# Filler matmuls of a gated-DeltaNet encoder: whole rows of three at one spot per inversion level, in place of single matmuls at three spots

### What does this kernel compute?

```python
def chunk_gated_delta_rule(q, k, v, g, beta):      # per head, forward and reverse
    ...
    lmat = jnp.where(strict, beta[..., :, None] * kk * decay, 0.0) + eye
    t_inv = lax.linalg.triangular_solve(lmat, jnp.broadcast_to(eye, lmat.shape),
                                        left_side=True, lower=True, unit_diagonal=True)
    u = jnp.einsum("bhnij,bhnjd->bhnid", t_inv, v * beta[..., None])
    ...
def token_mixing(x, w_in, ...):
    proj = jnp.einsum("btd,de->bte", x, w_in)
    qkv_dn, z, b_dn, a_dn, q_sw, k_sw, v_sw, gates = jnp.split(proj, offs, axis=-1)
    ...
def swiglu_ffn(x, w_gate_up, w_down):
    gu = jnp.einsum("btd,df->btf", x, w_gate_up)
    gate, up = jnp.split(gu, 2, axis=-1)
    return jnp.einsum("btf,fd->btd", jax.nn.silu(gate) * up, w_down)
```

### Which lines change?

A fill step is now a row of three matmuls and no longer one matmul. The spots A and B of every level are gone; what a level gives is issued at L, behind both NAh-by-Y products. Counted in matmuls, the levels of a head gave 5, 6, 6, 6, 6, 6 (35) and now give 6, 3, 6, 3, 6, 3 (27); T gives 6 in place of 0, and P3 9 in place of 7. E, F, S0 to S3, P1 and P2 give what they gave (3, 6, 6, 3, 3, 9, 3, 3). Every head but the last has 78 before and after. The last head gave 36 in its levels and 48 behind them, and has 36 (6 in each level) and 48 again, set out a little differently. The work is the same, in the same order of units.

```diff
-STEPS = [(p, k) for p, (kind, n, f) in enumerate(ORDER) for k in range(1 if f is None else 3 * KT)]
-SPOTS = tuple(f"{spot}{lev}" for lev in range(1, 7) for spot in "ABL") + (
-    "E", "T", "F", "S0", "S1", "S2", "S3", "P1", "P2", "P3")
-AHEAD = (6, 12)
-SHARE = dict(zip(SPOTS, (0, 2, 3, 1, 2, 3, 1, 2, 3, 1, 2, 3, 1, 2, 3, 1, 2, 3, 3, 0, 6, 6, 3, 3, 9, 3, 3, 7)))
-SHARE_LAST = dict(zip(SPOTS, (1, 2, 3, 1, 2, 3, 1, 2, 3, 1, 2, 3, 1, 2, 3, 1, 2, 3, 6, 6, 9, 4, 8, 6, 9, 0, 0, 0)))
+STEPS = [(p, k) for p, (kind, n, f) in enumerate(ORDER) for k in range(1 if f is None else KT)]
+SPOTS = ("L1", "L2", "L3", "L4", "L5", "L6", "E", "T", "F", "S0", "S1", "S2", "S3", "P1", "P2", "P3")
+AHEAD = (2, 4)
+SHARE = dict(zip(SPOTS, (2, 1, 2, 1, 2, 1, 1, 2, 2, 2, 1, 1, 3, 1, 1, 3)))
+SHARE_LAST = dict(zip(SPOTS, (2, 2, 2, 2, 2, 2, 2, 2, 3, 2, 2, 2, 3, 0, 0, 0)))
...
-                            row, part = divmod(k, 3)
-                            w = slice(row * P, (row + 1) * P)
-                            ins = mm(PS[:, bank, :], (wl if part == 1 else wh)[w_slot][:, w],
-                                     (xl if part == 2 else xh)[:, row, :], start=k == 0, stop=k == 3 * KT - 1)
-                            if k == 3 * KT - 1:
+                            w = slice(k * P, (k + 1) * P)
+                            ins = product(PS[:, bank, :], wh[w_slot][:, w], wl[w_slot][:, w], xh[:, k, :], xl[:, k, :],
+                                          k == 0, k == KT - 1)
+                            if k == KT - 1:
                                 ins.then_inc(unit_done, 1)
...
                     for lev in range(1, 7):
-                        fill(share(h, f"A{lev}"))
                         for r in range(2):
                             if lev == 1:
                                 pe.wait_ge(na_hi, n * 2 + r + 1)
...
                             ins.then_inc(v_mm[r], 1)
-                            fill(share(h, f"{'BL'[r]}{lev}"))
+                        fill(share(h, f"L{lev}"))
```

### What does the profiler show before the change?

How to read it: one execution, slowest core, us unless ns; L and a number is a source line. 1 busy time by engine, 2 the same in 40 slices (tenths; PEclk the granted TensorE clock), 3 DMA queues, 4 the chain that set the end, 5 groups by cost and what they waited for, 6 DMA issues and landing times.

```text
span 2355.3 us, 34310 instructions
## 1 busy us (share of the span) xinstructions
PE 2270.8 (96%) x13528; PEld 1825.0 (77%) x13528; DVE 1143.1 (49%) x1960; ACT 837.2 (36%) x2252; POOL 1147.3 (49%) x674
## 2 busy tenths in 40 slices
PE   8999999999999999999999999999899999999997
PEld 7877787777777788888777778778777777888885
DVE  4677787764444611110256777877644466111003
ACT  3554444466641211110046444444655402111100
POOL 5453333434337466666545443333343385666664
PEclk9999999999999999999999999999999999999998
DMA  4221111111124233223222211211111332323322
GB/s 151 75 78 46 50 55 46 55 42 50 52 73 150 72 99 99 92 97 99 92 99 74 72 52 41 55 54 46 51 46 54 108 111 96 94 94 99 116 90 81
DMA packets 53887, 182.65 MB, mean 78 GB/s; under 512 B 7520, under 2 KB 8160, under 8 KB 53728
## 3 DMA queue, kind: packets, MB, share of 16 engines
q1 hardware_dynamic: 48976, 167.01, 22.2%
q10 hardware_dynamic: 4752, 13.45, 1.6%
HBM read 169.94 MB, written 4.19 MB: 74 GB/s over the span
## 4 chain that ended last, share of the span: by engine, by line
PE 87%; DVE 8%; issue 2%; ACT 2%; DMA 1%; POOL 0%; DVEq 0%; SPq 0%; ACTq 0%; POOLq 0%
PE PS L583 19%; PE PS L585 18%; PE PS L584 18%; PE PS L751 12%; PE PS L840 2%; PE PS L829 2%; PE PS L954 2%; PE PS L1021 2%; PE PS L844 2%; PE PS L968 1%; PE PS L899 1%; PE PS L883 1%; PE PS L780 1%; PE PS L890 1%; PE PS L914 1%
## 5 line engine op out<-in xcount | busy, mean ns | idle before, releaser
L544 POOL TENSOR_SCALAR wh<-w_raw 128x1024 fp32r<-128x1024 f32 (+1 forms) x255 | 279.1, 1095 | 1019.2 <-DMA w_raw<-stream 1018.8
L547 POOL TENSOR_TENSOR wl<-w_raw,wh 128x1024 fp32r<-128x1024 f32 (+1 forms) x255 | 615.7, 2414 | 21.3
L583 PE MATMUL PS<-xh,wh 128*128 128x512 f32 x992 | 397.5, 401 | 8.9 <-issue 6.3
L585 PE MATMUL PS<-xl,wh 128*128 128x512 f32 x992 | 389.1, 392 | 0.0
L584 PE MATMUL PS<-xh,wl 128*128 128x512 f32 x992 | 388.5, 392 | 0.0
L583 PEld LDWEIGHTS PS<-xh,wh 128*128 128x128 f32 x992 | 187.5, 189 | 55.6 <-issue 12.8
L585 PEld LDWEIGHTS PS<-xl,wh 128*128 128x128 f32 x992 | 187.5, 189 | 40.5
L584 PEld LDWEIGHTS PS<-xh,wl 128*128 128x128 f32 x992 | 187.9, 189 | 36.9
L1990 DVE TENSOR_TENSOR hf<-sg,PS 128x512 f32<-128x512 f32 x44 | 30.3, 688 | 357.0 <-PE PS L585 357.0
L751 PE MATMUL PS<-xl,wh 128*128 128x512 f32 x448 | 201.8, 451 | 0.0
L1640 DVE SCALAR_TENSOR_TENSOR conv_acc<-PS,cw,conv_acc 128x510 f32<-128x510 f32 x192 | 143.9, 749 | 99.6 <-ACT conv_acc L1183 94.2
(11 more groups left out here) (287 smaller groups left out, 4844.2 us busy)
## 6 DMA issues: line engine op xcount, KB each, us to landing
w_raw<-stream SPq DMA_DIRECT2D x254, 512.0 KB, 3.4
w_raw_spare<-stream SPq DMA_DIRECT2D x46, 512.0 KB, 3.4
x<-x_in ACTq DMA_DIRECT2D x6, 512.0 KB, 7.5
qx<-qx SPq DMA_DIRECT2D x48, 64.0 KB, 2.0
raw<-raw SPq DMA_DIRECT2D x32, 64.0 KB, 2.0
ln_g<-ln_rows ACTq DMA_DIRECT2D x4, 512.0 KB, 4.3
ln_b<-ln_rows ACTq DMA_DIRECT2D x4, 512.0 KB, 5.2
x_park<-x ACTq DMA_DIRECT2D x4, 512.0 KB, 4.1
```

The lines of the kernel that those rows point to most:

```text
L544: nc.gpsimd.tensor_scalar(wh[s][:, w], w_raw[s][:, w], 1.0, 1.0, ALU.mult, ALU.mult).then_inc(w_hi_done, 1)
L547: nc.gpsimd.tensor_tensor(wl[s][:, w], w_raw[s][:, w], wh[s][:, w].bitcast(F32), ALU.subtract).then_inc(split_done, 1)
L583: mm(o, ah, bh, start=first, stop=False)
L585: return mm(o, ah, bl, start=False, stop=last)
```

### How fast was the old version?

| | |
|---|---|
| median of three runs | 2357.41 us (2357.09 to 2360.62) |
| the profiled execution | 2357.09 us, span 2355.3 us |
| granted TensorE clock, mean of the span | 0.989 of full speed |
| TensorE (PE) busy | 2270.8 us (96%), 13528 matmuls |
| TensorE weight loads (PEld) | 1825.0 us (77%) |
| VectorE (DVE) busy | 1143.1 us (49%) |
| ScalarE (ACT) busy | 837.2 us (36%) |
| GpSimd (POOL) busy | 1147.3 us (49%) |
| share of PE in the chain that ended last | 87% |

### Faster or slower?

The kernel now needs 0.97% more time.

The changed kernel takes 2381.40 us (median of four runs, 2380.96 to 2385.32) against 2359.01 us before (four runs, 2357.09 to 2362.39; the page before is of the first): ratio 1.0097, 95% interval 1.008 to 1.0114, or +22.4 us. The forecast was 2386 us, range 2370 to 2402.

The account below looks back on a forecast made before the run. TensorE, 96% busy, bounds the kernel. Per head 3.2 us idle less 0.9 us saved turns is 2.3 us, over 16 heads +37 us; some 8 us comes back, giving +29 us: 2386 us, range 2370 to 2402.

Parts of the forecast that it names:

- What bounds the heads: Whole kernel: TensorE is the bound, 96% busy, and inside the heads it hardly waits.
- The main cause: At changes of level: without fillers covering the copies of Y, TensorE idles about 0.70 us, four times a head; 3.2 us a head.
- the two gaps of a change of level: Before the NAh-by-Y products: 0.32 us idle waiting for VectorE's Y (r = 0), another 0.39 us for ScalarE's (r = 1).
- The two gaps are separate prices: At each change of level: the waits for r = 0 and r = 1 add up, to about 0.70 us idle.
- The count of these turns: In the levels: two filler groups dropped in each of six, 0.08 us each, save 0.96 us a head, less 0.08 at T.
- Three matmuls behind the products cover the mask of V: At L: three matmuls still suffice, as X by V needs r = 1 only after 0.44 us of r = 0.
- The granted clock stays: Whole kernel: the granted clock was expected to stay as before; no time was added for it.
- What comes back: Waits on V in level 1 and on NAT: some 8 us returns, since VectorE has more time around T and P3.
- The other side: Y comes sooner, idle stays under 0.15 us a level, saved turns (15 us) win: about 2350 us; faster had chance 0.07.

### Why was the prediction right, and which term was mis-sized?

**What bounds the heads: right.** TensorE, 96% busy before and after, paid for the idle gaps that the change opened. The stretches with the heads grew by 21.7 us of the 24.7 us by which the profiled span grew.

**The main cause: right, and shown.** Each of a head's six levels begins with two products of NAh by Y, r = 0 and r = 1, which need the Y that VectorE and ScalarE copy out of PSUM. The one filler ahead of the first product and the two ahead of the second used to run during these copies; with all fillers behind both products, TensorE comes to both waits early and stands idle. With only that changed (the filler ahead of a level and the two between its products moved behind them, still single matmuls, all totals kept) the kernel took 2393.4 us against 2361.2, ratio 1.0134 (1.0117 to 1.0151), which is more than the changed kernel's 1.0097. The forecast had 0.32 and 0.39 us for the two gaps of a change of level; the trace after shows 0.31 and 0.44 us, and a level with six fillers takes 3.47 us in place of 2.95.

**The two gaps are separate prices: right.** With only the cover of r = 1 removed a level took 0.29 us more and the kernel 1.0062; with only that of r = 0 removed, 0.22 us and 1.0048; with both, 0.52 us a level. The forecast's terms, a gap less one turn from f16 to wide matmuls, give 0.31 and 0.24 us. The turn itself (0.31 us for a first filler, 0.23 us for a following one) stands in the trace after as before. The count of these turns was one a head too high: the forecast dropped two groups in each of the six levels, but level 1 had no filler ahead of it in any head but the last, so 0.88 us a head and not 0.96 us was saved there, some 1 us in all.

**Three matmuls behind the products cover the mask of V: right.** In the levels with three fillers the product of X by V, which needs the V that VectorE masks, starts on time, and such a level is 2.77 us, three fillers of 0.23 us below one with six, within 0.01 us.

**The granted clock stays: right.** It is 1.00 in the heads before and after, the 2.4 GHz level, though each change of level now holds two idle gaps of 0.3 to 0.4 us. The Trainium skill, "TensorE: Matmul & The Clock Gate", section "HAM oscillation — how this bites in real kernels", tells of a matmul kernel in which TensorE's waits for data brought its clock down each time. The trace here shows none of that for its gaps of 0.31 and 0.44 us.

**What comes back: the term that was mis-sized.** The forecast took 37 us of cost and 8 us back, as VectorE would have more time around T and P3, two spots late in the head that gained six and two fillers, and would keep TensorE waiting less for V in level 1 and for NAT. In the traces a head without other waits lost 2.6 us (levels 17.4 us with 35 fillers before, 18.2 us with 27 after, and 8 x 0.23 us for the fillers that went elsewhere), 14 such heads 36 us; the last head of each layer, which keeps all 36 fillers in its levels, grew by 3 us in total for both. Against these 39 us the heads grew by 21.7, so some 18 us came back and not 8. The 8 us were sized by printed idle times, which understate: those for V and NAT fell by 9.7 us (13.1 to 3.4). By distances of starts, the levels of the 14 heads stood 15.3 us above their undisturbed length before and 3.7 us after, so 11.6 us came back there, and some 6.5 us in the rest of the heads. The two misses, cost and return, partly cancel, and the total came nearer than its terms.

As for the reason given, it is not borne out for T: six fillers there with the covers kept made the kernel about 6 us faster (0.9973 of before), but left the wait for V at 8.2 us (7.1 before) and for NAT at 5.3 us (6.0). For P3 an effect is shown: two more fillers there, taken from level 6 of the kernel with both covers gone, brought it from 1.0134 to 1.0095 of the kernel before, shortened its heads from 736.8 to 726.9 us, and cut the wait for V from 6.5 to 1.8 us.

How they did it, as far as the traces show, is that they moved VectorE's operations out from under GpSimd's passes; no run moved such a pass by itself. Of the 9.9 us saved in the heads by those two fillers, 9.3 lie in the fifth head of each layer. There the kernel without these two fillers has VectorE's mask of X at 1.99 us in place of 0.42 and a masked copy of NAT at 2.92 us in place of 0.74, each under a GpSimd pass over a weight tile. Of the eight kernels traced, all five with seven fillers at P3 have both long operations in both fifth heads, the kernel before among them; the three with nine, the changed kernel among them, have neither there. The fifth heads took 48.0 and 46.5 us before and 45.1 us each after, though each lost its 2.6 us like the others: that is some 9.5 of the 18 us. It is a shift and not a cure: VectorE's busy time in the heads is 520.9 us before and 505.8 us after, for the same instructions, but one of its two-input products (DT by ht) takes 6 us more in total after. In the kernel before, the slow copy looks like this:

```profile
391.21 2.91 POOL L547 TENSOR_TENSOR wl<-w_raw,wh 128x1024 fp32r<-128x1024 f32 x1
...
391.79 2.92 DVE L1594 COPY_PREDICATED NAT<-cst,minus_id 128x512 f32<-128x512 int32 x1
```

The copy begins while the pass runs and ends at 394.71, 0.59 us behind the pass. Three more such copies in that trace begin 0.2 to 0.6 us into a pass and end 0.59 to 0.60 us behind it, and all four slow masks of X end 0.27 or 0.28 us behind theirs. The Trainium skill, "SBUF — State Buffer", section "SBUF: two separate sides", says that VectorE and GpSimd share a pair of ports by an exclusive lock, which a VectorE operation with two SBUF inputs needs, and that the loser blocks until the winner is through. This trace agrees: both long operations have two SBUF inputs and end a fixed time behind the GpSimd pass, and the one beside them with an input in PSUM keeps its 0.68 us.

**Open:** how the other 9 us that came back divide between T, the uneven levels and shifts of this kind; and why the two covers together cost some 7 us more in the heads than the sum of each alone. The grain of three does not show in it: the new shares in single matmuls gave 1.0090, the changed kernel 1.0097, with overlapping intervals.

**The other side.** The forecast's case for a faster kernel was that Y would come sooner once both products are issued together. It hardly does: from X by V to the next level's product the distance is 1.18 us after and 1.20 before.

### What carries over to other kernels?

Filler work on the engine that bounds the kernel was worth more just ahead of each wait than in one piece: here one matmul of 0.23 us ahead of the first wait and two ahead of the second saved 0.5 us a level, although every extra group costs 0.08 us for the turn between f16 and wide matmuls. Price a removed cover by distances of starts, from when the engine is free to when the tile is in; the printed idle times had 18 us of more than 48. The same holds for what a change may give back: the printed waits for V and NAT fell by 9.7 us where some 18 us came back. And expect that shifting the bound engine's work shifts how VectorE's operations with two SBUF inputs fall beside GpSimd's passes: the same few operations cost or saved about 9 us, nearly as much as the cheaper of the two covers (11 us).

### What did the hardware show beyond the forecast?

- A VectorE operation of 0.42 us took 1.99 us, and one of 0.74 us took 2.92 us, when it began under a running GpSimd pass of 2.4 and 2.9 us; both operations read two SBUF tiles. One with an input in PSUM took its usual 0.68 us there. The GpSimd pass need not read two tiles itself: under one of 1.36 us with a single input the 0.42 us mask took 1.27 us.
- The effect repeats: it falls on the same head in both layers (391.8 and 1562.4 us for NAT in the kernel before, 2.92 and 2.93 us long), so it is a fixed cost of a schedule. With two fillers of 0.23 us moved from level 6 to the end of the head it was gone from that head.
